# A one-core encoder trunk: token sums of squares by matmuls with one moving column instead of 256

## The chip, the cores and the metric

The kernel runs on one core of a Trainium2 chip. The metric is the device time of one execution in microseconds (us). Time before the change: 2116.46 us, the median of 3 runs (2115.54 to 2118.68).

## What is computed

The reference is a trunk of two layers on a sequence of 256 tokens with 1024 features. Each layer is a token mixer (chunked attention, retention and a diagonal state-space model side by side) and a channel mixer (PEER: product keys pick 16 of 16384 experts per head), each behind an RMS norm with a shift and a scale from a conditioning vector. A last RMS norm ends the trunk, so there are five norms over the features of a token: two in each layer and the final one. What matters here:

```python
def _rms(x):
    xf = x.astype(jnp.float32)
    return xf * lax.rsqrt(jnp.mean(xf * xf, axis=-1, keepdims=True) + EPS)
...
    for layer in range(DEPTH):
        hmix = rms_norm(x, norm_mix[layer]) * (1.0 + sc1) + sh1
        proj = hmix @ w_in[layer]
        ...
        x = x + g1 * (merged @ w_out[layer])
        hffn = rms_norm(x, norm_ffn[layer]) * (1.0 + sc2) + sh2
        x = x + g2 * peer(hffn, peer_w_q[layer], peer_subkeys[layer], peer_u[layer], peer_v[layer])
    return rms_norm(x, final_norm)
```

## The kernel before

Everything stays on chip between the stages. The state x is held with features on the partitions: eight tiles of 128 features by 256 tokens (`X[:, k, :]`, k from 0 to 7, named x_T in the trace). The order of the work is written out by hand, one instruction stream for each engine, with semaphores between them; no scheduler moves anything.

The five norms are numbered n = 0 to 4: n = 0 and 2 stand ahead of the input projections of the two layers (L624), n = 1 and 3 ahead of the query projections of PEER (L797 to L799), n = 4 ahead of the output. One norm is a chain over three engines:

1. ScalarE squares tile after tile of x, each when it is ready (L1050, eight of 128x256), and then loads the table of the square root ahead of its wait (L1052).
2. TensorE adds the squares over the features (`sum_squares`, L586 on). The stationary operand is a 128x128 tile of ones, the moving one a tile of squares of 256 columns (L592). All 128 rows of the result hold the same 256 sums, in one PSUM bank: bank 0 for an even n, bank 4 for an odd one.
3. VectorE (`rms`, L1300 on) needs the sums with tokens on the partitions. For each half of 128 tokens it multiplies the 128x128 block of sums by the identity and adds along the rows (L1307), which leaves the diagonal: 1/D times the sum, plus EPS. Then ScalarE takes the root (L1052), VectorE the reciprocal (L1312) and writes two diagonal matrices (L1314).
4. TensorE multiplies them by the ones (L598), which spreads 1/rms over all partitions, and VectorE scales x with it (L1321).

In norms 1 and 3 the sums are split. The output projection (L766) makes the eight tiles of x one after the other; behind the seventh TensorE adds the squares of tiles 0 to 3, then it makes the eighth, and adds the squares of tiles 4 to 7. VectorE updates x in pairs of tiles (L1586). In norm 0 the chain stands inside a row of products of the conditioning vector on VectorE (L1432), and norm 2 and 4 follow the last expert products (L890) and 16 transposes (L932) of the layer, whose results VectorE adds to x (L1794). In layer 0, ScalarE splits a weight tile (L1041) ahead of the squares of norm 1.

A matmul on f32 operands is issued once in the program and stands in the trace as two records (passes) with a weight load each; a transpose stands there as one.

Of the kernel before, what the change touches and what calls it, by code (L numbers as in the profile page):

```python
# [24 lines left out]
ALU = mybir.AluOpType  # L25
# [3 lines left out]
P = 128  # L29
L = 2  # L30
D = 1024
T = 256
KT = D // P
TT = T // P
# [14 lines left out]
EPS = 1e-6  # L49
# [39 lines left out]
def trunk(nc, xT, c, cols, fcol, w_ada, w_in, w_out, w_q, w_glu, rel_bias, b_re, b_im, c_re, c_im,  # L89
          subkeys, u_tab, v_tab, ident_c, iota_c, decay_c, rope_c, perm_c, mask_c, outT):  # L90
    ctx = ExitStack()
    with ctx:
# [20 lines left out]
        SQ = at("squares", 7936, [P, KT, T])  # L113
# [15 lines left out]
        DIAG = at("rstd_diagonal", 50688, [P, TT, P])  # L129
        RS = at("rstd", 53064, [P, TT])  # L130
# [78 lines left out]
        ONES = at("ones", 51200, [P, P])  # L209
        IOTA = at("iota", 51328, [P, T])  # L210
        IDENT = at("ident", 51584, [P, P])
# [20 lines left out]
        PS = ctx.enter_context(nc.psum_tensor("ps", [P, 8, 512], F32))  # L232
# [26 lines left out]
        var_done = sem("var_done")  # L259
# [323 lines left out]
        def _(pe):  # L583
            mm = nc.tensor.matmul

            def sum_squares(n, ks=range(KT)):  # L586

                pe.wait_ge(ones_ready, n // 2 + 1)
                bank = 4 * (n % 2)
                for k in ks:  # L590
                    pe.wait_ge(squared, n * KT + k + 1)
                    last = mm(PS[:, bank, 0:T], ONES[:, :], SQ[:, k, :], start=(k == 0), stop=(k == KT - 1))  # L592
                if k == KT - 1:
                    last.then_inc(sumsq, 1)

                    pe.wait_ge(diag_done, n + 1)
                    for t in range(TT):
                        last = mm(PS[:, bank + 2, t * P:(t + 1) * P], ONES[:, :], DIAG[:, t, :], start=True, stop=True)  # L598
                    last.then_inc(rstd_mm, 1)

            for l in range(L):
# [84 lines left out]
                for a in range(6):  # L686
                    last = mm(ps[:, a * T:(a + 1) * T], MT[:, 0, 0:P], QK[:, a, :], start=True, stop=True)
# [6 lines left out]
                for t in range(TT):  # L694
                    for k in range(2):
                        last = mm(PS[:, 3 + t, :], YG[:, k, t * P:(t + 1) * P], WGLU[:, k, :], start=(k == 0), stop=(k == 1))
# [7 lines left out]
                for h in range(NH):  # L704
                    last = mm(ps[:, 768 + h * T:768 + (h + 1) * T], QA[:, h % 2, h // 2, P:T], KA[:, h // 2, :],
                              start=True, stop=True)
# [7 lines left out]
                for h in range(NH):  # L714
                    o = 1536 + h * P
                    last = mm(ps[:, o:o + P], QK[:, 3 + h // 2, P:T], QM[:, h % 2, h // 2, P:T], start=True, stop=True)
# [8 lines left out]
                for h in range(NH):  # L725
                    for b in range(2):
                        o = (6 + 2 * h + b) * P
                        last = nc.tensor.transpose(ps[:, o:o + P], SB[:, h, b * P:(b + 1) * P], IDENT[:, :])
# [7 lines left out]
                for h in range(NH):  # L736
                    o = PS[:, 1, h * HD:(h + 1) * HD]
                    mm(o, SR0[:, h, P:T], VR[:, 0, h * HD:(h + 1) * HD], start=True, stop=False)
                    last = mm(o, SR1[:, h, :], VR[:, 1, h * HD:(h + 1) * HD], start=False, stop=True)
# [5 lines left out]
                for h in range(NH):  # L745
                    o = PS[:, 3, h * HD:(h + 1) * HD]
                    mm(o, PT[:, 6 + 2 * h, :], VA[:, 0, h * HD:(h + 1) * HD], start=True, stop=False)
                    last = mm(o, PT[:, 7 + 2 * h, :], VA[:, 1, h * HD:(h + 1) * HD], start=False, stop=True)
# [541 lines left out]
        def _(dve):  # L1290
# [9 lines left out]
            def rms(n):  # L1300

                dve.wait_ge(sumsq, n + 1)
                bank = 4 * (n % 2)
                if n == 0:
                    dve.wait_ge(in_const, 16)
                for t in range(TT):
                    last = v.tensor_tensor_reduce(out=DIAG[:, t, :], in0=PS[:, bank, t * P:(t + 1) * P], in1=IDENT[:, :],  # L1307
                                                  scale=1.0 / D, scalar=EPS, op0=ALU.mult, op1=ALU.add,
                                                  accum_out=RS[:, t:t + 1])
                last.then_inc(var_done, 1)  # L1310
                dve.wait_ge(std_done, n + 1)
                link(v.reciprocal(RS[:, :], RS[:, :]))  # L1312
                for t in range(TT):
                    last = v.tensor_scalar(DIAG[:, t, :], IDENT[:, :], RS[:, t:t + 1], None, ALU.mult)  # L1314
                last.then_inc(diag_done, 1)
# [546 lines left out]
```

## Time and profile before

| | us |
|---|---|
| median of 3 runs | 2116.46 |
| the profiled execution, its own time | 2115.24 |
| span of its instructions | 2113.5 |
| TensorE busy | 2022.2 (96%) |
| VectorE busy | 1572.1 (74%) |
| ScalarE busy | 974.8 (46%) |
| GpSimd busy | 265.2 (13%) |
| mean granted clock of TensorE | 0.989 |

The page shares the span among the engines (busy time), then follows the work that ended last back to the start (the chain). The expert products, L881, L883 and L890, hold most of it. The instructions of the change are small groups: the sums of squares are 80 passes in all with 21.5 us, the diagonal products 10 with 2.5 us. So the stretches around the five norms are to be read one at a time, in the timeline, in the chain over a window, and in the table of stretches with the granted clock. The granted clock is 1.00 for 2.4 GHz and 0.50 for 1.2 GHz.

### The profile page before, as it was taken

How to read it: one execution, taken by the hardware profiler on the slowest of the kernel's cores; microseconds unless marked ns; L12 is line 12 of the kernel's file. 1: busy time of each engine (PE TensorE's matmuls, PEld its weight loads, DVE VectorE, ACT ScalarE, POOL GpSimd, SP SyncE). 2: the span in 40 equal slices, each digit the busy share in tenths (PEclk: the TensorE clock that was granted, in tenths of full speed). 3: DMA queues.
4: the chain of work that ended last, by engine and by line, in shares of the span. 5: the costliest groups of instructions: out<-in, count | busy, mean ns of one | idle time of the engine just before them, and what ended most of it. 6: DMA issues, size and time to landing. Idle time of an engine off the chain costs nothing.

```text
span 2113.5 us, 33847 instructions
## 1 busy us (share of the span) xinstructions
PE 2022.2 (96%) x11108; PEld 1734.9 (82%) x11108; DVE 1572.1 (74%) x3451; ACT 974.8 (46%) x1619; POOL 265.2 (13%) x309
## 2 busy tenths in 40 slices
PE   4998998899999999999999989999999999999998
PEld 3797988788888888888778989898888888888776
DVE  8884888676888888888666358996767676768854
ACT  3223337655444444444532142585555555554443
POOL 2002438400000000000010033590000000000000
PEclk9999999999999999999999999999999999999999
DMA  9376311355778877555443362114555565554562
GB/s 370 143 265 253 119 54 50 106 190 186 271 283 291 307 279 272 205 182 212 168 158 110 120 239 81 66 63 163 188 189 188 207 210 202 185 185 176 178 241 68
DMA packets 115738, 392.17 MB, mean 186 GB/s; under 512 B 12752, under 2 KB 20816, under 8 KB 115152
## 3 DMA queue, kind: packets, MB, share of 16 engines
q1 hardware_dynamic: 115664, 391.21, 51.8%
q8 instruction: 43, 0.70, 0.1%
q14 instruction: 31, 0.25, 0.0%
HBM read 384.35 MB, written 6.82 MB: 185 GB/s over the span
## 4 chain that ended last, share of the span: by engine, by line
PE 67%; DVE 21%; issue 5%; ACT 3%; DVEq 1%; DMA 1%; POOL 1%; SPq 0%
PE ps L890 25%; PE ps L881 13%; PE ps L883 6%; PE ps L624 5%; DVE v_lo L1698 4%; PE ps L852 3%; PE ps L637 3%; DVE next_w_ada_ring L1743 3%; PE ps L766 2%; DVE u_lo L1693 2%; DVE onehot_gate L1677 2%; DVE gated L1706 1%; PE ps L797 1%; ACT gelu L1242 1%; PE ps L792 1%
## 5 line engine op out<-in xcount | busy, mean ns | idle before, releaser
L881 PE MATMUL ps<-h_hi_lo,u_hi 128*128 128x512 f32 x1728 | 630.2, 399 | 6.3 <-DVE u_lo L1693 5.8
L883 PE MATMUL ps<-h_hi_lo,u_lo 128*128 128x256 f32 x1512 | 425.1, 281 | 0.0
L881 PEld LDWEIGHTS ps<-h_hi_lo,u_hi 128*128 128x128 f32 x1728 | 325.9, 189 | 76.6 <-issue 6.5
L883 PEld LDWEIGHTS ps<-h_hi_lo,u_lo 128*128 128x128 f32 x1512 | 286.7, 190 | 8.2
L890 PE MATMUL ps<-v_hi,gated_hi 128*128 128x512 f32 x864 | 271.9, 396 | 5.6 <-DVE gated_lo L1712 4.5
L1693 DVE TENSOR_TENSOR u_lo<-weight_ring,u_hi 128x1024 fp32r<-128x1024 f32 x216 | 263.6, 1221 | 14.9 <-ACT u_hi L1231 11.1
L890 PE MATMUL ps<-v_lo,gated_hi 128*128 128x512 f32 x864 | 268.2, 392 | 0.0
L890 PE MATMUL ps<-v_hi,gated_lo 128*128 128x512 f32 x864 | 266.4, 389 | 0.0
L1698 DVE TENSOR_TENSOR v_lo<-weight_ring,v_hi 128x1024 fp32r<-128x1024 f32 x216 | 263.2, 1218 | 0.6 <-ACT v_hi L1236 0.6
L1236 ACT ACTIVATE v_hi<-weight_ring 128x1024 fp32r<-128x1024 f32 x216 | 227.4, 1053 | 55.6 <-PE ps L890 55.5
L1242 ACT ACTIVATE gelu<-gelu 128x256 f32<-128x256 f32 x216 | 90.3, 418 | 328.3 <-DVE gelu L1702 328.3
L1231 ACT ACTIVATE u_hi<-weight_ring 128x1024 fp32r<-128x1024 f32 x216 | 227.5, 1054 | 13.7 <-DMA weight_ring<-in_u_tab_dram 13.4
L890 PEld LDWEIGHTS ps<-v_lo,gated_hi 128*128 128x128 f32 x864 | 162.2, 188 | 36.2
L890 PEld LDWEIGHTS ps<-v_hi,gated_lo 128*128 128x128 f32 x864 | 162.2, 188 | 35.9
L890 PEld LDWEIGHTS ps<-v_hi,gated_hi 128*128 128x128 f32 x864 | 157.4, 188 | 41.4 <-issue 13.4
L1706 DVE TENSOR_TENSOR gated<-gelu,gates_T 128x256 f32<-128x256 f32 x216 | 91.9, 426 | 133.2 <-ACT gelu L1242 133.2
L1240 ACT ACTIVATE gelu<-ps 128x256 f32<-128x256 f32 x216 | 81.4, 377 | 218.3 <-PE ps L881 218.2
L995 POOL TENSOR_SCALAR onehot_key<-iota,key_columns 128x128 f32<-128x128 f32 x192 | 157.9, 837 | 2.3 <-PE ps L852 2.3
L852 PEld LDWEIGHTS ps<-onehot_gate,onehot_key 128*128 128x128 f32 x1024 | 132.7, 191 | 29.2 <-DVE onehot_gate L1673 11.4
L852 PE MATMUL ps<-onehot_gate,onehot_key 128*128 128x128 f32 x1024 | 136.6, 276 | 15.6 <-DVE onehot_gate L1673 8.8
L1710 DVE CAST gated_hi<-gated 128x256 fp32r<-128x256 f32 x216 | 63.5, 294 | 105.7 <-PE ps L890 100.8
L985 POOL TENSOR_TENSOR w_q_lo<-weight_ring,w_q_hi 128x1024 fp32r<-128x1024 f32 x32 | 76.0, 2378 | 343.7 <-ACT w_q_hi L1041 343.7
(315 smaller groups left out, 3094.9 us busy)
## 6 DMA issues: line engine op xcount, KB each, us to landing
weight_ring<-in_u_tab_dram SPq DMA_DIRECT2D x224, 512.0 KB, 4.5
weight_ring<-in_v_tab_dram SPq DMA_DIRECT2D x216, 512.0 KB, 3.5
next_w_ada_ring<-in_w_ada_dram SPq DMA_DIRECT2D x56, 512.0 KB, 4.5
weight_ring<-in_w_in_dram SPq DMA_DIRECT2D x46, 512.0 KB, 3.6
w_ada_ring<-in_w_ada_dram SPq DMA_DIRECT2D x40, 512.0 KB, 8.9
v_tail<-in_v_tab_dram SPq DMA_DIRECT2D x40, 512.0 KB, 4.5
weight_ring<-in_w_q_dram SPq DMA_DIRECT2D x32, 512.0 KB, 3.5
u_ahead<-in_u_tab_dram SPq DMA_DIRECT2D x22, 512.0 KB, 8.6
```

Of the source, the lines that this page charges most:

```text
L624: last = mm(PS[:, bank, 0:T], w[:, k, :], HT[:, k, :], start=(k == 0), stop=(k == KT - 1))
L852: last = mm(PS[:, c % 4, q * P:(q + 1) * P], OHB[:, c % 4, q, :], OHA[:, c % 4, q, :], start=True, stop=True)
L881: last = mm(both, UH[:, b, k, :], HB[:, :, k, :], start=(k == 0), stop=(k == KT - 1))
L883: mm(PS[:, 4 + b, 0:T], UL[:, b, k, :], HH[:, k, :], start=False, stop=False)
L890: last = mm(PS[:, 2 * t + d, :], g[:, t * P:(t + 1) * P], v[:, b, d * 512:(d + 1) * 512], start=start and n == 0, stop=stop and n == 2)
L995: last = nc.gpsimd.tensor_scalar(OHB[:, POOL_GROUPS[b] % 4, q, :], IOTA[:, 0:P], KEY4[:, b, q:q + 1], None, ALU.is_equal)
L1231: return fn(UH[:, b, :, :], RING[:, slot, :].rearrange("p (k n) -> p k n", n=P), ACT.Copy).then_inc(u_hi, 1)
L1236: return fn(VH[:, b, :], RING[:, slot, :], ACT.Copy).then_inc(v_hi, 1)
L1242: return fn(GE[:, b, :], GE[:, b, :], ACT.Gelu_apprx_tanh).then_inc(gelu_done, 1)
L1693: v.tensor_tensor(UL[:, b, :, :], RING[:, b, :].rearrange("p (k n) -> p k n", n=P), UH[:, b, :, :].bitcast(F32), ALU.subtract).then_inc(u_ ...
L1698: v.tensor_tensor(VL[:, b, :], RING[:, 2 + b, :], VH[:, b, :].bitcast(F32), ALU.subtract).then_inc(v_split, 1)
L1706: v.tensor_tensor(G32[:, :], GE[:, b, :], WT[:, i, :], ALU.mult).then_inc(g_prod, 1)
```

## The change

The squares become the stationary operand and the ones the moving one, with a single column. For each tile k there are two matmuls, one for each half of the tokens; the sums come out with tokens on the partitions, one column in each of two PSUM banks. The two products with the identity on VectorE go; one TENSOR_SCALAR on 128x2 elements takes their place. Roots, diagonals, the spreading matmuls and everything else stay.

```diff
                 for k in ks:
                     pe.wait_ge(squared, n * KT + k + 1)
-                    last = mm(PS[:, bank, 0:T], ONES[:, :], SQ[:, k, :], start=(k == 0), stop=(k == KT - 1))
+                    for t in range(TT):
+                        last = mm(PS[:, bank + t, 0:1], SQ[:, k, t * P:(t + 1) * P], ONES[:, 0:1], start=(k == 0),
+                                  stop=(k == KT - 1))
...
                 dve.wait_ge(sumsq, n + 1)
                 bank = 4 * (n % 2)
+                v.tensor_scalar(RS[:, :], PS[:, bank:bank + TT, 0], 1.0 / D, EPS, ALU.mult, ALU.add).then_inc(var_done, 1)
                 if n == 0:
                     dve.wait_ge(in_const, 16)
-                for t in range(TT):
-                    last = v.tensor_tensor_reduce(out=DIAG[:, t, :], in0=PS[:, bank, t * P:(t + 1) * P], in1=IDENT[:, :],
-                                                  scale=1.0 / D, scalar=EPS, op0=ALU.mult, op1=ALU.add,
-                                                  accum_out=RS[:, t:t + 1])
-                last.then_inc(var_done, 1)
                 dve.wait_ge(std_done, n + 1)
```

TensorE in norm 1, before: the last tile of the output projection with four tiles of squares behind it, then the spreading matmuls and the first query product. The name ahead of the comma is the moving operand.

```order
L766 MATMUL ps<-merged_T,weight_ring 128x256 [waits ring_loaded_2]
L766 MATMUL ps<-merged_T,weight_ring 128x256 x7
L592 MATMUL ps<-squares,ones 128x256 [waits squared,ones_ready]
L592 MATMUL ps<-squares,ones 128x256 [waits squared] x3
L598 MATMUL ps<-rstd_diagonal,ones 128x128 [waits rstd_diagonal_done]
```

The same place with the change:

```order
L768 MATMUL ps<-merged_T,weight_ring 128x256 [waits ring_loaded_2]
L768 MATMUL ps<-merged_T,weight_ring 128x256 x7
L593 MATMUL ps<-ones,squares 128x1 [waits squared,ones_ready]
L593 MATMUL ps<-ones,squares 128x1
L593 MATMUL ps<-ones,squares 128x1 [waits squared]
L593 MATMUL ps<-ones,squares 128x1
L593 MATMUL ps<-ones,squares 128x1 [waits squared]
L593 MATMUL ps<-ones,squares 128x1
L593 MATMUL ps<-ones,squares 128x1 [waits squared]
L593 MATMUL ps<-ones,squares 128x1
L600 MATMUL ps<-rstd_diagonal,ones 128x128 [waits rstd_diagonal_done]
```

Four matmuls became eight, with a wait ahead of each second one; nothing changed its place.

VectorE in norm 1, before:

```order
L1307 ISA rstd_diagonal,rstd<-ps,ident 128x128 [waits sumsq_done,x_ready]
L1307 ISA rstd 128x1
L1307 ISA rstd_diagonal,rstd<-ps,ident 128x128
L1307 ISA rstd 128x1
L1312 RECIPROCAL rstd<-rstd 128x2 [waits std_done]
```

And with the change:

```order
L1306 TENSOR_SCALAR rstd<-ps 128x2 [waits sumsq_done,x_ready]
L1310 RECIPROCAL rstd<-rstd 128x2 [waits std_done]
```

Four instructions became one, at the same place in the queue.

## Rows read from the trace of the kernel before

**Rows 1.** The page, its first part: span and busy time of each engine

```profile
span 2113.5 us, 33847 instructions
PE 2022.2 (96%) x11108; PEld 1734.9 (82%) x11108; DVE 1572.1 (74%) x3451; ACT 974.8 (46%) x1619; POOL 265.2 (13%) x309
```

**Rows 2.** Timeline of norm 4: start us, us, engine line op out<-in xcount [idle before <-releaser]

```profile
2097.72 0.39 PE L890 MATMUL ps<-v_hi,gated_ahead_lo 128*128 128x512 f32 x1
...
2097.95 2.04 PE L932 MATMUL ps<-ident,mixed 128*128 128x128 f32 x16
...
2100.10 3.16 ACT L1050 ACTIVATE squares<-x_T 128x256 f32<-128x256 f32 x8 [1.36 <-DVE x_T L1794]
...
2100.66 3.69 PE L592 MATMUL ps<-squares,ones 128*128 128x256 f32 x16 [0.68 <-ACT squares L1050]
2103.28 1.28 ACT L1052 ACT_TABLE_LOAD   x1
2104.50 0.29 DVE L1307 CUSTOM_DVE_ANT_0 rstd_diagonal<-ps,ident 128x128 f32<-128x128 f32 x1 [1.69 <-PE ps L592]
...
2105.05 0.20 ACT L1052 ACTIVATE rstd<-rstd 128x2 f32<-128x2 f32 x1 [0.48 <-DVE rstd L1307]
2105.28 0.17 DVE L1312 RECIPROCAL rstd<-rstd 128x2 f32<-128x2 f32 x1 [0.27 <-ACT rstd L1052]
```

**Rows 3.** Timeline of norm 1

```profile
179.09 3.62 PE L766 MATMUL ps<-merged_T,weight_ring 128*128 128x256 f32 x16
...
183.73 1.13 PE L592 MATMUL ps<-squares,ones 128*128 128x256 f32 x4 [0.16 <-ACT squares L1050]
184.08 1.28 ACT L1052 ACT_TABLE_LOAD   x1
...
185.55 0.20 ACT L1052 ACTIVATE rstd<-rstd 128x2 f32<-128x2 f32 x1 [0.18 <-DVE rstd L1307]
...
186.52 0.71 PE L598 MATMUL ps<-rstd_diagonal,ones 128*128 128x128 f32 x4 [1.66 <-DVE rstd_diagonal L1314]
```

**Rows 4.** Timeline of norm 0

```profile
16.01 5.91 PE L592 MATMUL ps<-squares,ones 128*128 128x256 f32 x16 [16.01 <-ACT squares L1050]
...
26.60 0.29 DVE L1307 CUSTOM_DVE_ANT_0 rstd_diagonal<-ps,ident 128x128 f32<-128x128 f32 x1
...
28.11 1.22 PE L598 MATMUL ps<-rstd_diagonal,ones 128*128 128x128 f32 x4 [6.20 <-DVE rstd_diagonal L1314]
```

**Rows 5.** The chain around norm 3: start us, us, engine and line of each piece

```profile
1220.33 1.73 PE ps L592 x8
...
1226.54 1.15 PE ps L592 x4
```

**Rows 6.** Timeline of TensorE in the retention products, 64 moving columns a pass

```profile
136.01 0.39 PE L738 MATMUL ps<-v_ret,ret_scores 128*128 128x64 f32 x2
...
138.24 0.39 PE L738 MATMUL ps<-v_ret,ret_scores 128*128 128x64 f32 x2
```

**Rows 7.** That line alone: durations in ns, min/median/max, first and last start

```profile
L738 PEld LDWEIGHTS ps<-v_ret,ret_scores x24: 192/192/192, 136.0 to 1181.9; 128*128 128x128 f32 x24
```

**Rows 8.** Stretches: busy us of PE, PEld, DVE, ACT, POOL, clock, DMA share, GB/s

```profile
27.00:27.50 0.50, 0.00 (x0) 0.00 (x0) 0.23 (x3) 0.20 (x1) 0.00 (x0) 0.83 1.07 426
134.70:142.70 8.00, 8.00 (x74) 8.00 (x73) 6.00 (x10) 0.04 (x1) 0.00 (x0) 1.00 0.81 292
187.70:188.10 0.40, 0.00 (x0) 0.00 (x0) 0.40 (x3) 0.31 (x1) 0.40 (x1) 0.57 0.83 338
189.50:194.50 5.00, 4.95 (x23) 4.98 (x24) 4.63 (x12) 2.54 (x5) 0.00 (x0) 0.50 1.02 418
1078.60:1079.30 0.70, 0.00 (x0) 0.00 (x0) 0.70 (x3) 0.58 (x2) 0.00 (x0) 0.53 1.18 438
1232.00:1232.60 0.60, 0.24 (x1) 0.27 (x2) 0.60 (x3) 0.00 (x0) 0.00 (x0) 0.70 0.99 403
2109.00:2110.00 1.00, 0.00 (x0) 0.00 (x0) 0.99 (x3) 0.00 (x0) 0.00 (x0) 0.73 0.55 186
```

**Rows 9.** Timeline of TensorE in norm 2

```profile
1072.03 3.69 PE L592 MATMUL ps<-squares,ones 128*128 128x256 f32 x16 [0.68 <-ACT squares L1050]
```

## The prediction

> **What bounds the kernel now.** I read the page first, to see which engine has slack: TensorE is busy for 96% of a span of 2113.5 us, VectorE for 74% [rows 1]. Nearly all of it is expert work that the change doesn't touch, so shares of busy time say nothing of its worth. I then took the timeline at each of the five norms, to see what waits for what. There TensorE is not the bound; a norm is a chain of handovers in which each engine waits for the one before. In norm 4 the sums run from 2100.66 for 3.69 us, VectorE starts its diagonal products at 2104.50, and ScalarE can take the root at 2105.05 [rows 2]. Every step of that chain is on the path that sets the end. Last I took the chain of waits around norms 1 and 3, where half of the sums stand in the middle of the output projection, and the table of stretches for the granted clock, because the change takes nearly all columns out of a stretch of some 4 us.
>
> **VectorE's part.** The two diagonal products take from 2104.50 to the root's start at 2105.05, 0.55 us [rows 2]. In their place stands one TENSOR_SCALAR on 128x2. No row shows it; the nearest is the RECIPROCAL on 128x2 with 0.17 us, and with the 0.04 us between the products' end and the root I take 0.21. Its source is PSUM, so it may be 0.1 dearer; it can't be cheaper than nothing. That saves 0.34 us a norm (0.24 to 0.5). In norms 0, 2 and 4 all of it is on the path: 3 x 0.34 = 1.02. In norms 1 and 3 another thing is late next. The square root's table load runs on ScalarE from 184.08 to 185.36, and the root started at 185.55 [rows 3], so no more than 0.19 can come off; I take 0.17, together 0.34. In norm 4 that load ends at 2104.56 [rows 2] and the new root would start at 2104.71, so it doesn't bind. VectorE's part is -1.36 us.
>
> **TensorE's part.** Norm 4 has 8 x 2 passes of 256 columns now and gets 8 x 2 x 2 = 32 passes of one column, each with its own load of 128x128 squares. With one column a pass has hardly anything to stream, so the load sets the pace. The nearest row is the passes with 64 columns: from 136.01 to 138.24 there are ten pairs, 20 passes [rows 6], or 0.1115 us a pass, and a pass lasts 0.39 - 0.11 = 0.28. Each load lasts 0.192 [rows 7], so loads overlap with loads and passes. So norm 4 takes about 0.11 for the first load, 31 x 0.1115 = 3.46 and 0.28 for the last pass, 3.85 us against 3.69: +0.16. ScalarE squares a tile in 0.40 (8 in 3.16) [rows 2], four passes take 0.45, so TensorE stays the slower of the two, as it was. Norm 2 is the same chain, row for row 1028.63 us earlier (its sums start at 1072.03 [rows 9]), +0.16. In norm 3 the first half took 1.73 us for 8 passes [rows 5], and the output projection stands right behind; 16 x 0.1115 = 1.78, +0.05. Norm 1 is paced by the squares there: 0. The second halves of norms 1 and 3 end about where they did (183.73 + 0.11 + 7 x 0.1115 + 0.28 = 184.90 against 184.86 [rows 3]), and ahead of the table load's end by enough. In norm 0 the sums are done at 21.9 and VectorE comes to them at 26.6 [rows 4], behind its products with the conditioning vector, so 3 us more there would be hidden; if that cover were gone, it would cost what norm 4 does. TensorE's part is +0.37, and if a one-column pass ends sooner than one of 64 it could be -0.1. With VectorE's: -1.0 us.
>
> The Trainium skill (TensorE: Matmul & The Clock Gate, LDWEIGHTS) has a load cost its columns over 1.2 GHz, 107 ns for 128; by that the 31 passes would take 3.3 us instead of 3.46 and the sum would be about -1.3.
>
> **The clock.** Each norm is followed by a fall to the half clock. How long after TensorE's passes? Norm 0: the sums ended at 21.9, the clock fell at 27.3. Norm 1: 184.86 and 187.8. Norm 2: 1075.72 and 1078.6. Norm 3: 1227.7 and 1232.2. Norm 4: 2104.35 and 2109.5 [rows 2 to 5, 8, 9], each fall read from a stretch whose clock lies between 0.50 and 1.00. The lags are 5.4, 2.9, 2.9, 4.6 and 5.1 us, with a mean of 4.2; the four spreading passes inside didn't hold it. After the change the last passes with many columns are the transposes in norms 2 and 4, which end at 2099.99 in norm 4 [rows 2] and, 1028.63 earlier, at 1071.36 in norm 2. If a pass of one column does not hold the clock, it falls at the mean lag at 1075.55 and 2104.2, 0.3 us before the last one-column pass ends. The spreading passes, 0.71 us at full clock [rows 3], took 1.22 in norm 0, where the clock had fallen [rows 4]: +0.51 each. I take the same ratio, 1.7, for what is left of the one-column passes: 0.23 each. Together +1.5. In norm 1 the projection ends at 182.7 [rows 3], and norm 3 has the same pattern; at the mean lag the clock falls when the spreading passes are about over: 0. The query and input products behind norms 1 to 3 began at the half clock already [rows 8], so nothing more is lost there. At the shortest lag the price is 1.14 each in norms 2 and 4 and 0.51 in all four, 4.3; at the longest 0.51 twice, 1.0.
>
> **Forecast:** -1.0 + 1.5 = +0.5 us (0.0 to +3.3). The profiled execution's own time would go from 2115.24 (its span and 1.74 around it) to 2115.7. It stood 1.2 us below the median of the runs shown; against that median I predict 2117.0. A measurement of this kernel tells a change from none at about 0.2%, 4.2 us, so this is no change.
>
> **The rivals.**
>
> *The clock holds.* The loads or the single columns keep it as the 256 columns did. For it: a stretch of 8 us with 64-column passes, bound by loads, kept 1.00 [rows 8]. Against it: those streamed 64 times as many columns. Then -1.0 remains: 2115.5.
>
> *Slower: neither transposes nor one-column passes hold the clock.* The mechanism sits in norms 2 and 4. The last passes that count would be those of L890, which end at 2098.11 in norm 4 [rows 2] and at 1069.48 in norm 2. At the shortest lag the clock falls at 1072.4, with 3.5 us of one-column passes to come: 2.45 + 0.51 in each of the two norms, and 0.51 in norms 1 and 3, together 6.9; less 1.0 that is +5.9, 2122.4. It decides below a lag of about 3.6 us; at the mean lag it gives +3.1, which is still no change. For it: two of five lags were that short. Against it: the three longer ones, and that the clock stayed at 1.00 through transposes and sums in both norms.
> The Trainium skill (TensorE: Matmul & The Clock Gate, Part 4: PE-mode transpose) has transposes not counted as work by the clock's gate; that is this rival's premise, and the trace of before doesn't decide it, because wide passes came right behind.
>
> *Slower: the loads don't hide.* If a load must wait for the pass ahead of it, because a single column leaves nothing to hide behind, a pass costs 0.19. Norms 2 and 4 then take 32 x 0.19 + 0.28 = 6.36, +2.67 each; the first halves of norms 1 and 3 16 x 0.19 = 3.04, about +1.2 each; the second halves +0.3 each. Less 1.36 that is +7.0: 2123.5. Against it: the 64-column passes at 0.1115 had no more time than their loads either.
>
> *Faster: a fall is missed.* The query products behind norm 1 ran 5 us at the half clock [rows 8]. If norms that are a little shorter let the clock stay up behind two of them, some 2 to 3 us come back at each, about -5 with the rest: 2111.5. Against it: the change makes the idle time for TensorE's array longer, not shorter.
>
> **How the numbers follow.** Forecast 0.44, clock holds 0.28, neither holds 0.15, loads don't hide 0.05, a fall is missed 0.04; 0.04 for a shift by the clock's chance between runs (the runs of before lie 3.1 us apart). Faster by over 0.2% is the missed fall and a hundredth: 0.05. Slower is the two slow rivals: 0.20. The same: 0.75. The range reaches down to the holding clock less a microsecond for the runs' own spread, 2114.4, and up past the forecast's end at 2119.8 to most of the way to the rival's 2122.4, 2121.5; what is left out is the missed fall, the loads that don't hide and half of the short lag.
>
> **What would show it.** VectorE: one instruction of 0.17 to 0.27 us, the root 0.2 us after it starts; in norms 1 and 3 the root right at the table load's end. TensorE: 32 passes about 0.11 apart and a stretch of about 3.85 us in norm 4; 0.19 apart would be the third rival. Clock: a stretch below 1.00 ahead of the spreading passes in norms 2 and 4, and those at about 1.2 us; at 0.71 the clock held. A fall before 1073 would be the second rival. I am wrong if the run gains over 2 us, or if the squares' passes wait for something other than loads.

## The result and the profile after

The changed kernel took 2109.53 us, the median of 11 runs (2105.93 to 2113.37), beside 2115.09 of the kernel before, the median of 11 runs (2110.24 to 2118.68). The ratio is 0.9978, with an interval of [0.9969, 0.9987]: it is 0.2% faster, just past what can be told from no change. Its profiled execution took 2108.17 us, its span 2106.3, 7.2 less than before's 2113.5.

The page after, its first part:

```profile
span 2106.3 us, 33992 instructions
PE 2025.9 (96%) x11188; PEld 1744.7 (83%) x11188; DVE 1571.7 (75%) x3436; ACT 974.7 (46%) x1619; POOL 259.5 (12%) x309
```

TensorE has its 80 passes more, VectorE 15 records less, and neither has lost 7 us of work [rows 1]. So the shares don't tell where the time came from, as they didn't tell what the change is worth. POOL is the odd one: the change doesn't touch it, it has as many instructions as before, and it is busy 5.7 us less.

Norm 4 after, in the timeline, against [rows 2]:

```profile
2090.67 2.03 PE L934 MATMUL ps<-ident,mixed 128*128 128x128 f32 x16
...
2093.37 3.70 PE L593 MATMUL ps<-ones,squares 128*128 128x1 f32 x32 [0.68 <-ACT squares L1052]
2095.99 1.28 ACT L1054 ACT_TABLE_LOAD   x1
2097.20 0.16 DVE L1306 TENSOR_SCALAR rstd<-ps 128x2 f32<-128x2 f32 x1 [1.68 <-PE ps L593]
2097.39 0.20 ACT L1054 ACTIVATE rstd<-rstd 128x2 f32<-128x2 f32 x1
...
2098.37 1.22 PE L600 MATMUL ps<-rstd_diagonal,ones 128*128 128x128 f32 x4 [1.29 <-DVE rstd_diagonal L1312]
```

From the sums' start to the root's it was 2105.05 - 2100.66 = 4.39 us and is 2097.39 - 2093.37 = 4.02. The spreading passes behind it take 1.22. So this norm shows what the change was thought to do, on a scale of half a microsecond. The same place in norm 2:

```profile
1062.15 2.03 PE L934 MATMUL ps<-ident,mixed 128*128 128x128 f32 x16
1064.85 5.11 PE L593 MATMUL ps<-ones,squares 128*128 128x1 f32 x32 [0.68 <-ACT squares L1052]
1071.24 1.22 PE L600 MATMUL ps<-rstd_diagonal,ones 128*128 128x128 f32 x4 [1.28 <-DVE rstd_diagonal L1312]
1073.74 4.50 PE L626 MATMUL ps<-h_T,weight_ring 128*128 128x256 f32 x12 [1.27 <-ACT h_T L1061]
```

Here the same 32 passes take 5.11 us. The table of stretches (busy us of PE, PEld, DVE, ACT, POOL, then the granted clock, DMA share, GB/s) says why:

```profile
1062.00:1066.80 4.80, 4.12 (x36) 3.69 (x34) 3.86 (x10) 3.11 (x9) 0.00 (x0) 1.00 0.71 236
1066.80:1070.00 3.20, 3.16 (x16) 3.08 (x15) 0.20 (x1) 1.93 (x3) 0.00 (x0) 0.51 1.00 368
1070.00:1073.70 3.70, 1.22 (x4) 0.93 (x4) 2.02 (x8) 0.82 (x3) 0.20 (x1) 0.50 1.06 411
```

The clock goes from its upper level to the half (1.2 GHz) at 1066.9, in the middle of the one-column passes, 2.7 us behind the last transpose (1062.15 + 2.03 = 1064.18) and 2.0 us behind the first one-column pass, though TensorE is busy without a gap from that pass on. It comes back at 1077.1.

**Where the 7.2 us came from.** I followed ScalarE's instructions through both traces, since it takes part in every stage with as many of them in both, and took the differences of their start times. At the start of layer 0's gate loop (the one-hots of the picked keys, L1671 to L1677 on VectorE and L995 on POOL before; L1669 to L1675 and L997 after) the changed kernel was 1.6 us late, and at the loop's end 7.5 us ahead. That is 9.1 us in a loop with no instruction changed. Behind it the lead falls to 6.2 at norm 2's root and stands at 7.2 in the end. The loop works in rounds of 32 tokens. POOL in one round of layer 0, before, with the next round's first group:

```profile
329.44 3.88 POOL L995 TENSOR_SCALAR onehot_key<-iota,key_columns 128x128 f32<-128x128 f32 x4
...
333.66 3.80 POOL L995 TENSOR_SCALAR onehot_key<-iota,key_columns 128x128 f32<-128x128 f32 x4
...
337.60 2.53 POOL L995 TENSOR_SCALAR onehot_key<-iota,key_columns 128x128 f32<-128x128 f32 x4
...
341.98 3.88 POOL L995 TENSOR_SCALAR onehot_key<-iota,key_columns 128x128 f32<-128x128 f32 x4
```

And after:

```profile
328.64 3.34 POOL L997 TENSOR_SCALAR onehot_key<-iota,key_columns 128x128 f32<-128x128 f32 x4
...
332.12 3.25 POOL L997 TENSOR_SCALAR onehot_key<-iota,key_columns 128x128 f32<-128x128 f32 x4
...
335.51 2.98 POOL L997 TENSOR_SCALAR onehot_key<-iota,key_columns 128x128 f32<-128x128 f32 x4
...
339.83 3.34 POOL L997 TENSOR_SCALAR onehot_key<-iota,key_columns 128x128 f32<-128x128 f32 x4
```

A round is 341.98 - 329.44 = 12.54 us before and 339.83 - 328.64 = 11.19 after; I call these the long and the short round. From the second of the eight rounds to the last group of the loop, POOL's starts at 304.67 and 391.67 before and at 306.25 and 384.17 after, it is 87.00 us against 77.92, so 9.1 less. Two stretches of before show that its own layer 1 has the short one:

```profile
310.00:390.00 80.00, 69.95 (x507) 63.22 (x507) 64.28 (x158) 59.72 (x160) 71.63 (x98) 1.00 0.17 57
1350.00:1430.00 80.00, 77.65 (x575) 72.45 (x574) 72.94 (x176) 67.56 (x181) 72.44 (x106) 1.00 0.18 59
```

In 80 us layer 0 gets through 507 passes and layer 1 through 575, with the clock at 1.00 in both. After, layer 0 does the same:

```profile
310.00:390.00 80.00, 77.59 (x575) 72.42 (x574) 71.58 (x171) 67.15 (x178) 70.91 (x103) 1.00 0.18 59
```

The long rounds begin behind an instruction that comes late. VectorE in layer 0, before, the group at 307.02, and the wait for TensorE that a long round has:

```profile
304.56 1.22 DVE L1677 TENSOR_SCALAR onehot_gate<-iota,picks_T 128x128 f32<-128x128 f32 x4
...
307.02 1.40 DVE L1677 TENSOR_SCALAR onehot_gate<-iota,picks_T 128x128 f32<-128x128 f32 x4
...
313.76 0.82 DVE L1671 TENSOR_TENSOR onehot_key<-iota,picks_T 128x512 f32<-128x512 f32 x1 [1.77 <-PE ps L852]
```

It is the first group of the loop proper, and takes 1.40 us where its neighbour takes 1.22: its second instruction starts some 0.2 us late. After, the same group takes 1.11 and the wait is 0.68:

```profile
308.59 1.11 DVE L1675 TENSOR_SCALAR onehot_gate<-iota,picks_T 128x128 f32<-128x128 f32 x4
309.85 0.79 DVE L1669 TENSOR_TENSOR onehot_key<-iota,picks_T 128x512 f32<-128x512 f32 x1
...
314.37 0.69 DVE L1669 TENSOR_TENSOR onehot_key<-iota,picks_T 128x512 f32<-128x512 f32 x1 [0.68 <-PE ps L854]
```

But after has a late instruction too, three further on: the one at 309.85 starts 0.15 behind the end of the group ahead of it, where neighbours overlap by 0.08. Layer 1 of before has it at the same place, and short rounds as well. So a late instruction alone doesn't make the rounds long; at most its place does.

What differs between the kernels here is how many VectorE instructions stand ahead of the loop, six records fewer at layer 0 and twelve at layer 1, and when the loop starts. The experiments take these apart, and the norm's own parts with them.

### The profile page after: what moved, and what is told of

Read it like the earlier page. It is cut to its first block, busy times and chain, and to the rows that moved or that the text cites. A ratio compares the mean times of both kernels' runs of the same rounds, so it can differ in the third digit from the quotient of the medians.

```text
span 2106.3 us, 33992 instructions
## 1 busy us (share of the span) xinstructions
PE 2025.9 (96%) x11188; PEld 1744.7 (83%) x11188; DVE 1571.7 (75%) x3436; ACT 974.7 (46%) x1619; POOL 259.5 (12%) x309
## 4 chain that ended last, share of the span: by engine, by line
PE 66%; DVE 22%; issue 6%; ACT 3%; DVEq 1%; POOL 1%; DMA 1%; SPq 0%
PE ps L892 25%; PE ps L883 13%; PE ps L885 6%; PE ps L626 5%; DVE v_lo L1696 4%; PE ps L639 3%; PE ps L768 3%; DVE next_w_ada_ring L1741 3%; DVE u_lo L1691 2%; DVE onehot_gate L1675 2%; PE ps L854 2%; DVE gated L1704 1%; ACT gelu L1244 1%; PE ps L799 1%; PE ps L794 1%
## 5 line engine op out<-in xcount | busy, mean ns | idle before, releaser
L1691 DVE TENSOR_TENSOR u_lo<-weight_ring,u_hi 128x1024 fp32r<-128x1024 f32 x216 | 263.6, 1221 | 14.4 <-ACT u_hi L1233 11.2
L1233 ACT ACTIVATE u_hi<-weight_ring 128x1024 fp32r<-128x1024 f32 x216 | 227.4, 1054 | 10.3 <-DMA weight_ring<-in_u_tab_dram 10.2
L997 POOL TENSOR_SCALAR onehot_key<-iota,key_columns 128x128 f32<-128x128 f32 x192 | 153.8, 815 | 1.8 <-PE ps L854 1.8
```

What stands on the lines that cost most here:

```text
L997: last = nc.gpsimd.tensor_scalar(OHB[:, POOL_GROUPS[b] % 4, q, :], IOTA[:, 0:P], KEY4[:, b, q:q + 1], None, ALU.is_equal)
L1233: return fn(UH[:, b, :, :], RING[:, slot, :].rearrange("p (k n) -> p k n", n=P), ACT.Copy).then_inc(u_hi, 1)
L1691: v.tensor_tensor(UL[:, b, :, :], RING[:, b, :].rearrange("p (k n) -> p k n", n=P), UH[:, b, :, :].bitcast(F32), ALU.subtract).then_inc(u_ ...
```

## The experiments

My theories were these. **Place**: the number of VectorE instructions ahead of a gate loop decides between long and short rounds, and the norms matter little. **Norms**: the shorter chain on VectorE, or the clock, gives the time. **Time of arrival**: the loop's start time, not its place, decides. The runs come in four sets. The kernel before measured 2115.11, 2114.91 and 2113.74 in the first three and 2113.42 (one run) in the fourth, so a difference of medians from two sets can hold a microsecond that isn't the kernels'.

### The two kernels again, and the diagonal products alone

First both kernels unchanged, to see whether each keeps its rounds.

> The kernel before, unchanged, profiled a second time. Theory A (the gate loop of layer 0 came to run in a slow rhythm in the profiled execution, 12.5 us a round of 32 tokens where layer 1 took 11.2, and which rhythm a layer falls into is a matter of the execution): the slow rhythm need not be in layer 0 this time, and the span moves by about 9 us for each layer that changes. Theory B (the rhythm belongs to the program): layer 0 at 12.5 us again and layer 1 at 11.2, span near 2113.5. Time against itself within 0.1% in both.

> The changed kernel, profiled a second time. Theory A: either layer's gate loop may take 12.5 us a round now, and the span is then some 9 us longer. Theory B: both layers at 11.2 again, span 2104 to 2109. Against the kernel before: 0.996 to 0.999 in either case.

Before again: 2114.33 (12 runs), ratio 1.0003 [0.9993, 1.0012]; rounds of 12.56 us in layer 0 and 11.18 in layer 1. After again: 2109.36 (9 runs), 0.9973 [0.9963, 0.9983]; 11.19 in both. The rounds belong to the program. One thing did not come back: in this profile of before the clock stayed at 1.00 through norm 2, where the first one had fallen at 1078.6 [rows 9 and the stretch at 1078.60 in rows 8].

Then the products put back, with the one-column sums kept. The new TENSOR_SCALAR still makes the variance; the products work on the identity and their sums go unread into scratch, and the root waits for them.

```diff
+                v.tensor_scalar(RS[:, :], PS[:, bank:bank + TT, 0], 1.0 / D, EPS, ALU.mult, ALU.add)
+                for t in range(TT):
+                    last = v.tensor_tensor_reduce(out=DIAG[:, t, :], in0=IDENT[:, :], in1=IDENT[:, :],
+                                                  scale=1.0 / D, scalar=EPS, op0=ALU.mult, op1=ALU.add,
+                                                  accum_out=SPARE[:, t:t + 1])
+                last.then_inc(var_done, 1)
```

> The changed kernel with VectorE's two products back in each norm (on the identity, into a scratch pair, behind the new TENSOR_SCALAR), so that TensorE's part of the change stands alone. If the gain lies in the shorter norms: 0.55 us back on the path in each of five norms, 2.5 us slower than the changed kernel. If the gain is the gate loop's rhythm: the norms are 0.5 us longer each and the rest depends on the rhythm alone, so a run with both loops at 11.2 us has a span of 2108 to 2110, one with a slow loop 9 us more. The spreading passes take 1.22 us at the half clock in most norms, since the one-column passes are still there.

It took 2120.76, the median of 8 runs, ratio 1.003 [1.0015, 1.0044]. That is 11.4 us above the changed kernel, where 2.5 were expected if the gain lay in the norms. But its profiled execution, the fastest of the eight, took 2111.23. That is a spread that no norm explains: the profiled one has short rounds in both layers, and the other seven lie at 2118.7 to 2122.9, about 9 us above. The same program, profiled again:

> The changed kernel with the two products back, profiled again, since its profiled execution was 9 us faster than its timed ones. If the timed ones had a slow gate loop this look may catch one: a layer at 12.5 us a round and a span near 2119. If it comes out at 2109 again with both loops at 11.2, the profiled executions differ from the timed ones in it.

It took 2124.97, with 11.19 us a round in layer 0 and 12.54 in layer 1. Its place is that of before plus two records at layer 0 and plus four at layer 1. So one program can have either round in a layer. Most of what looks like the products' price here is layer 1's loop. With short rounds in both layers the products cost 2111.23 - 2109.36 = 1.9 us, which is rough: it sets one execution against a median whose executions lie from 2107.04 to 2111.28.

### The wide sums with the short VectorE part

The other half of the change alone: 256-column sums as before, and the TENSOR_SCALAR on two columns of them. It leaves the diagonal out, so each token is scaled by another's sum.

```diff
+                v.tensor_scalar(RS[:, :], PS[:, bank, 0:TT], 1.0 / D, EPS, ALU.mult, ALU.add).then_inc(var_done, 1)
-                for t in range(TT):
-                    last = v.tensor_tensor_reduce(out=DIAG[:, t, :], in0=PS[:, bank, t * P:(t + 1) * P], in1=IDENT[:, :],
-                                                  scale=1.0 / D, scalar=EPS, op0=ALU.mult, op1=ALU.add,
-                                                  accum_out=RS[:, t:t + 1])
-                last.then_inc(var_done, 1)
```

> The kernel before with VectorE's part of the change alone: the sums stay 256 columns wide, and one TENSOR_SCALAR on 128x2 reads two of the columns in place of the two diagonal products. It leaves out the diagonal, so every token of a half is scaled by the sum of one token. Five norms lose 0.34 us each less the table load's limit, -1.3 us against before, and the clock stays up through the sums: spreading passes at 0.71 us in norms 1 to 4 as before. Against the changed kernel in the norms alone about 1.5 to 3 us better; with a slow gate loop 9 us worse all the same. Scaling by another token's sum changes which experts are picked but no amount of work.

2103.48 (5 runs), 0.9943 [0.993, 0.9956], with short rounds in both layers. VectorE's stream is the changed kernel's, instruction for instruction; only the sums differ, and the one-column form is 2109.36 - 2103.48 = 5.9 us slower, for 1.5 to 3 expected. In this kernel's norm 2 the clock stays up and the spreading passes take 0.71 us:

```profile
1065.64 3.69 PE L592 MATMUL ps<-squares,ones 128*128 128x256 f32 x16 [0.68 <-ACT squares L1050]
...
1070.61 0.71 PE L598 MATMUL ps<-rstd_diagonal,ones 128*128 128x128 f32 x4 [1.28 <-DVE rstd_diagonal L1310]
```

### The place of VectorE's instructions

Memsets of one unread column, issued by VectorE while it is idle, long before the first gate loop. They move every later instruction of VectorE along and do nothing else. Six of them put the changed kernel's layer 0 back in before's place:

```diff
+        PAD = at("pad", 52752, [P, 32])
...
+            for j in range(6):
+                v.memset(PAD[:, j:j + 1], 0.0)
```

> The changed kernel with six tiny memsets on VectorE in its idle start, so that from norm 1 on its instructions stand where they stood before the change (each norm lost three records, two norms lie ahead of layer 0's gate loop). Position theory (a register instruction inside VectorE's loop comes late because of where the loop stands in its instruction stream): layer 0 at 12.5 us a round again, with the late instruction once in each round, and 9 us slower than the changed kernel, 2118. Timing theory (the rhythm depends on when the loop starts): layer 0 stays at 11.2, 2109.

> The kernel before with two tiny memsets on VectorE in its idle start. All times ahead of the gate loop are those of before; its instructions stand two further on. Position theory: the slow rhythm is gone from layer 0 if two places are enough, 9 us faster than before, near 2106, and then faster than the changed kernel. Timing theory: 12.5 us a round as before, 2115.

The changed kernel with six: 2115.68 (11 runs), beside 2114.91 of before in the same set, ratio 1.0009 [1.0000, 1.0018]. The whole gain is gone, and layer 0's rounds are 12.54 us. The kernel before with two: 2106.83 (6 runs), 0.9963 [0.9951, 0.9975], with 11.19 in layer 0 and 11.18 in layer 1. Two instructions that compute nothing make the kernel before faster than the change does. POOL in the first of them:

```profile
330.12 3.88 POOL L998 TENSOR_SCALAR onehot_key<-iota,key_columns 128x128 f32<-128x128 f32 x4
...
334.34 3.80 POOL L998 TENSOR_SCALAR onehot_key<-iota,key_columns 128x128 f32<-128x128 f32 x4
```

These are before's 3.88 and 3.80, 0.7 us later in the program. Four and eight in the kernel before (the edit of the six, with 4 and 8), one execution each:

> The kernel before with four tiny memsets in VectorE's idle start. Layer 0's gate loop at 11.2 us a round (two places were enough to leave the slow one). Layer 1's stands four places further on, as in the version with the products back, where one of two looks had 12.5: with the position theory it is 12.5 in this look or 11.2, with a span near 2113 or 2104.

> The same with eight memsets. The position theory says nothing of which places are slow but that it is few of them: both layers at 11.2 us, span 2103 to 2107. If every added instruction just moved the start and the rhythm were chance, one layer in two would be slow.

2114.82 and 2111.62. Both have short rounds in layer 0 (11.19 and 11.18) and long ones in layer 1 (12.55 and 12.54). The second was a miss: with eight, short rounds were expected in both. The theory of the place doesn't say which places are long. Put together, relative to before's place:

| records more or fewer ahead of the loop | round, us |
|---|---|
| layer 0: -6, -5, +2, +4, +8 | 11.2 (twelve profiles) |
| layer 0: 0 | 12.54 to 12.56 (before twice, after with six) |
| layer 1: -12 to +2 | 11.2 |
| layer 1: +4 | 12.54 and 12.55, once 11.19 |
| layer 1: +8 | 12.54 |

### The time of arrival

One memset inside the changed kernel, between the first groups and the loop proper, in layer 0 alone; 256 columns of PSUM in one kernel, one column in its control. Both add one instruction, and only the first makes the next ones late.

```diff
+                if l == 0:
+                    v.memset(PS[:, 7, 0:T], 0.0)
```

> The changed kernel with one memset of 128x256 on VectorE (0.3 to 0.4 us, nobody reads it) right ahead of the gate loop of layer 0, once. If the slow rhythm is a state of the loop that a single late instruction starts and the four engines then keep up by themselves: layer 0 at 12.5 us a round for all rounds, though nothing is late in the later ones, and the span 9 us longer. If it needs its cause in each round: one long round of at most 11.6 and 11.2 afterwards.

> The same with one column in place of 256 (0.1 us or less), so that the place in the stream is that of e12 and the delay is nearly none. 11.2 us a round in layer 0 in both theories; 12.5 here would mean that the place does it and not the delay.

2108.29 and 2112.94, one execution each, with rounds of 11.18 us in both and in both layers; the 4.7 us between them lie elsewhere. The memset and the group behind it:

```profile
307.63 0.27 DVE L1682 MEMSET ps<- 128x256 f32 x1
307.82 1.05 DVE L1675 TENSOR_SCALAR onehot_gate<-iota,picks_T 128x128 f32<-128x128 f32 x4
308.88 0.79 DVE L1669 TENSOR_TENSOR onehot_key<-iota,picks_T 128x512 f32<-128x512 f32 x1
```

VectorE took the 0.2 us in and the loop stayed in the short rounds. So a delay of this size at this point does not tip it. Whether a longer one would, or one inside the group, wasn't tried. The start times of the loops, read from all fifteen profiles, speak against this theory too. In layer 1 VectorE's first gate instruction stands at 1326.4, 1329.2 and 1336.7 us where the rounds are long, and at 1326.6, 1329.0 and 1335.9 among others where they are short. In layer 0 the long ones start at 296.1 to 296.7, and short ones lie on both sides, the nearest at 295.7 and 296.7.

### Filling TensorE's waits

Last, the clock. Wide matmuls whose results nobody reads go behind the sums and behind the spreading passes; the kernel before also gets its two memsets. After gets the same without them.

```diff
                 if k == KT - 1:
                     last.then_inc(sumsq, 1)
+                    for _ in range(3):
+                        mm(PS[:, 3, 0:T], ONES[:, :], SQ[:, KT - 1, :], start=True, stop=True)
...
+                    if n < 2 * L:
+                        for _ in range(4 if n % 2 else 2):
+                            mm(PS[:, 3, 0:T], ONES[:, :], SQ[:, KT - 1, :], start=True, stop=True)
```

> The kernel before with the two memsets, and with wide matmuls that nobody reads (ones by the last squares, 256 columns) in TensorE's waits: three behind each norm's sums, and two (norms 0, 2) or four (norms 1, 3) behind the spreading passes. If the clock falls because the array stands still through the norm's tail: no fall at norm 2 and none or later ones at norms 1 and 3, the spreading passes at 0.71 us, and up to 5 us faster than the version without fillers, 2102 to 2105. If the fillers are too short or come in the way: 2106 to 2108 as without.

> The changed kernel with the same wide matmuls in TensorE's waits. If the change loses its time through the clock (one column a pass does not hold it): the fall at norm 2 is gone or later than the sums, the passes there take 3.7 us again in place of 5.1, and 3 to 6 us come back, 2103 to 2106, close to the wide form with the short VectorE part. If the loss is the loads' own pace, nothing comes back: 2109.

Both took 2102.58 (5 runs each), 0.9949 [0.9935, 0.9963] and 0.9952 [0.9938, 0.9967]. By the medians that is 4.2 us less than the kernel before with two memsets (2106.83) and 6.8 less than the changed kernel (2109.36); by the ratios to before in each set it is 3.0 and 4.4. TensorE in norm 2 of the former (L597 and L605 are the fillers):

```profile
1062.90 3.69 PE L593 MATMUL ps<-squares,ones 128*128 128x256 f32 x16 [0.68 <-ACT squares L1056]
1066.43 1.46 PE L597 MATMUL ps<-squares,ones 128*128 128x256 f32 x6
1068.25 0.71 PE L601 MATMUL ps<-rstd_diagonal,ones 128*128 128x128 f32 x4 [0.37 <-DVE rstd_diagonal L1320]
1068.80 1.03 PE L605 MATMUL ps<-squares,ones 128*128 128x256 f32 x4
1070.24 7.14 PE L630 MATMUL ps<-h_T,weight_ring 128*128 128x256 f32 x32 [0.41 <-ACT h_T L1065]
```

And of the latter:

```profile
1059.34 5.46 PE L593 MATMUL ps<-ones,squares 128*128 128x1 f32 x32 [0.68 <-ACT squares L1057]
1064.66 2.91 PE L598 MATMUL ps<-squares,ones 128*128 128x256 f32 x6
1067.36 0.83 PE L602 MATMUL ps<-rstd_diagonal,ones 128*128 128x128 f32 x4
...
1069.46 7.14 PE L631 MATMUL ps<-h_T,weight_ring 128*128 128x256 f32 x32 [0.41 <-ACT h_T L1066]
```

The one-column passes still lose the clock while they run (5.46 us, where the expectation had 3.7 and a fall gone or behind the sums). The fillers first run at twice their time (2.91 against 1.46), then the clock is back, and the input products behind them run 32 passes in 7.14 us at full clock in both. The first kernel's norm 2 had no fall without fillers either, so its gain lies elsewhere. The clock's records in the traces, from 50 to 2080 us of the span, have 27.3 us at the half level in the kernel before with two memsets and 20.5 with fillers, 44.4 in after and 27.3 with fillers. The two forms end level. That the one-column passes lose what the shorter VectorE part saves fits this, but wasn't measured apart. These two kernels beat both kernels of the case.

## Why the prediction was wrong

The forecast was 2117.0 with a range from 2114.4 to 2121.5, and the median came out at 2109.53.

**The step that failed** is the first: "Nearly all of it is expert work that the change doesn't touch". From there the sum went over the five norms alone, and took every other stage as unmoved. The gate loop of layer 0 is not touched in its instructions, but it gave 9.1 us (87.00 against 77.92), by 12.54 - 11.19 = 1.35 in each full round. This term was in no part of the sum and in no rival. It was to be seen: before's two layers run the same loop, and one does 507 passes in 80 us where the other does 575. Nobody could have said from the trace which way an edit would tip it, but a rival with its price stood there to be written: the short round in layer 0 for -9, or the long one in layer 1 for +9.

**The change in the norms** came out inside the forecast. With six memsets in the changed kernel, whose rounds are then before's, it measures 2115.68 - 2114.91 = +0.8 us, by the ratio's interval 0.0 to +3.8; against the kernel before with two memsets, both with short rounds in both layers but from two sets, 2109.36 - 2106.83 = +2.5. I had forecast +0.5 (0.0 to +3.3). The median of the changed kernel is then these +2.5 and the -8.1 that the short rounds were worth in the kernel before (2106.83 - 2114.91); in the trace the loop itself gave 9.1. That the norms came out in their range was luck: both of their parts were sized too small, with opposite signs, as the next paragraphs say.

**VectorE's part.** The TENSOR_SCALAR takes 0.16 us, the root starts 0.19 after it, for 0.21 predicted; PSUM as the source made it no dearer. In norm 1 the root stands at the table load's end, as said:

```profile
185.48 1.28 ACT L1054 ACT_TABLE_LOAD   x1
186.28 0.16 DVE L1306 TENSOR_SCALAR rstd<-ps 128x2 f32<-128x2 f32 x1 [1.27 <-PE ps L593]
186.77 0.20 ACT L1054 ACTIVATE rstd<-rstd 128x2 f32<-128x2 f32 x1
```

The price in the whole was put at -1.36 us. It measured about -1.9 in the products' return, by one execution, and 2103.48 - 2106.83 = -3.4 between the wide sums without and with the diagonal, from two sets. So the term was right in sign and probably too small; what the rest of it is stays open.

**TensorE's part.** 32 passes took 3.70 us in norm 4, for 3.85 predicted. With 0.25 for the last pass the 31 intervals are 3.45 / 31 = 0.111 us, the 0.1115 of the prediction; the 0.11 for the first load was too much. "The loads don't hide" (0.19 a pass) is refuted. All passes after:

```profile
L593 PEld LDWEIGHTS ps<-ones,squares x160: 186/192/337, 15.8 to 2096.8; 128*128 128x128 f32 x160
L593 PE MATMUL ps<-ones,squares x160: 167/250/353, 15.8 to 2096.8; 128*128 128x1 f32 x160
```

A load lasts 192 ns in the median and the passes follow each other at 111 ns, so loads overlap.

**The clock.** Single columns don't hold it, as forecast. In norm 4 it fell at 2097.7, 5.0 us behind the transposes' end; the stretches ahead of the spreading passes and over them:

```profile
2097.10:2098.30 1.20, 0.00 (x0) 0.00 (x0) 0.80 (x4) 0.38 (x2) 0.00 (x0) 0.75 0.00 0
2098.30:2099.60 1.30, 1.22 (x4) 0.93 (x4) 0.01 (x1) 0.00 (x0) 0.00 (x0) 0.50 0.00 0
```

In norm 2 it fell 2.7 us behind them, which cost 1.4 in the passes (5.11 against 3.70) and 0.5 in the spreading passes, 1.9 where the forecast had 0.74 for one norm. Norms 1 and 3 were put at 0; of the seven profiles with one-column sums and no fillers, six have the spreading passes of norm 1 at 1.22 us in place of 0.71, and four those of norm 3. In norm 0 single columns don't raise the clock either. Its first rise in the records comes at 19 to 22 us in the seven profiles with wide sums, while those run, and at 37 to 40 in the eight with one-column sums, behind them. Before falls again at 27.3 and is back at 37.6, so the input products begin at the half clock in both kernels.

From which passes the lag counts was the difference between the forecast and the second rival. The eight profiles with one-column sums hold 16 falls in norms 2 and 4:

| lag of the fall, us | shortest | median | longest |
|---|---|---|---|
| behind the transposes' end | 1.9 | 2.6 | 5.3 |
| behind the last expert product | 3.8 | 4.5 | 7.2 |
| the five falls of before, as in the prediction | 2.9 | 4.6 | 5.4 |
| behind wide sums, 25 falls of six profiles without fillers | 2.4 | 3.4 | 5.7 |

Against the five falls of before the count from the expert products fits better, as 11 of the 16 counted from the transposes lie below 2.9. Against all 25 neither fits: 7 of the 16 counted from the transposes lie below the shortest, and 3 counted from the expert products (6.9, 6.9 and 7.2) above the longest. So the traces don't decide whether transposes hold the clock; in every one of them one-column passes stand behind the transposes. The Trainium skill (TensorE: Matmul & The Clock Gate, Part 4: PE-mode transpose) has transposes uncounted, which is the count from the expert products; these lags neither bear it out nor refute it. No run took the transposes away alone. The rival at its mean lag was priced at +3.1, "which is still no change"; of the two measures of the norms, +0.8 lies nearer to the forecast's +0.5 and +2.5 nearer to the rival. Its +5.9 needed a lag below 3.6, which norm 2 and 4 of after didn't have (4.6 and 6.9).

**The second failed step** is "The query and input products behind norms 1 to 3 began at the half clock already [rows 8], so nothing more is lost there". The row was read rightly, but it was one execution. Of six profiles of kernels with wide sums and no fillers, the first of before alone shows a fall at norm 2. All eight profiles with one-column sums show one. Two stretches of the kernel before with two memsets, over the place where the first profile had fallen:

```profile
1060.00:1070.00 10.00, 9.32 (x49) 7.44 (x47) 4.78 (x11) 5.80 (x11) 0.00 (x0) 1.00 0.53 192
1070.00:1080.00 10.00, 7.06 (x34) 6.11 (x34) 4.46 (x16) 4.15 (x11) 5.06 (x12) 1.00 1.04 365
```

So the change turns a fall that seldom happened there into one that was always seen, with 10.2 us at the half clock in the profile of after. From 50 to 2080 us the clock was at the half level for 24 to 34 us in these six profiles, and for 38 to 51 in the seven with one-column sums and no fillers. The one-column form as a whole measured +5.9 against the wide one, where I had 0.37 + 1.5 = 1.9; the shorter VectorE part gave back more than I had taken for it.

"A fall is missed" has the sign of the result, but wasn't the cause: the clock fell at norms 1, 3 and 4 as before, and one fall was added at norm 2.

## What to carry to other kernels

Where a loop runs several times in a kernel, compare its rounds with each other before you price an edit elsewhere: two paces of the same code are a term of their own, and an edit may tip it. Before crediting a change below a per cent, run the kernel before with a few idle instructions on the same engine as a control; here two of them gave more than the change. Matmuls with one moving column saved no time here and cost the clock, and reading a fall of the clock from one profile is reading one throw.

## What was unexpected of the hardware

- The gate loop has two paces, 12.54 and 11.19 us a round, with the same instructions, data and granted clock. Once in the long one it stays for the whole loop: 97.6 us against 88.4 for a layer. In one program (the products put back) layer 1 had either.
- Which pace it is goes with the number of VectorE instructions ahead of the loop, in steps of a few. In before and with eight memsets an instruction of the loop's first group came late, by some 0.2 us; with four memsets by about 0.1, and in its later rounds nothing was late, yet they stayed long. Loops in short rounds had an instruction 0.2 us late as well, three places further on. Why an instruction comes late, and whether that is what tips the loop, stays open: no record of the trace shows it, and the one delay that was tried did not tip it.
- The clock fell at 1066.9 us while TensorE was busy without a gap, behind 2.0 us of one-column passes with their loads, and at norm 0 such passes didn't raise it (first rise at 39.5 us, for 20.5 with wide ones). Unread wide matmuls in TensorE's waits were worth 3.0 to 4.2 us to the kernel with wide sums and 4.4 to 6.8 to the one with single columns.
